# The second layer's modulation computed inside the first layer's attention

**Profile.** The page is one execution under the profiler, slowest core; times in us unless marked ns, Lnnn a source line. Parts: engine busy times, 40 slices in busy tenths (PEclk is TensorE's granted clock), DMA queues, the critical chain, the costliest instruction groups (busy, mean ns, idle before and its releaser), DMA issues. The chain is left out here.

```text
span 4179.3 us, 45236 instructions
## 1 busy us (share of the span) xinstructions
PE 2797.9 (67%) x15856; PEld 1170.4 (28%) x15856; DVE 2585.8 (62%) x5782; ACT 1215.1 (29%) x3912; POOL 1608.7 (38%) x1324
## 2 busy tenths in 40 slices
PE   3598967666566666657678867676676666666554
PEld 0255533322222222213221214433332222222111
DVE  1227358886766676678745445656887667676444
ACT  0112123332222322323332223522333223222222
POOL 0000024444444444445444441423544444444443
PEclk8799978887887788878899988888887878888777
DMA  9610079999999999999999995208999999999998
GB/s 400 244 41 15 1 313 412 416 412 421 421 418 420 415 416 418 421 418 411 414 421 420 420 420 201 79 25 349 415 418 404 419 420 414 419 419 415 420 419 338
DMA packets 212948, 1473.26 MB, mean 353 GB/s; under 512 B 28176, under 2 KB 30480, under 8 KB 45168
## 3 DMA queue, kind: packets, MB, share of 16 engines
q0 software_dynamic: 184320, 1342.26, 77.7%
q1 hardware_dynamic: 28400, 128.10, 7.8%
HBM read 1468.08 MB, written 2.20 MB: 352 GB/s over the span
## 5 line engine op out<-in xcount | busy, mean ns | idle before, releaser
L889 POOL DMA_INDIRECT peer_UV<-in_peer_uv,peer_experts x1280 | 1525.1, 1192 | 2384.1 <-PE peer_psY L1310 1602.3
L1310 PE MATMUL peer_psY<-peer_UV,peer_diag 64*64 64x512 f32 x10240 | 1651.3, 767 | 1114.6 <-ACT peer_diag L947 1074.2
L1185 DVE CUSTOM_DVE_ANT_0 peer_UV<-peer_UV,peer_h 128x1024 f32<-128x1024 f32 x1280 | 1564.8, 1224 | 1023.2 <-DMA peer_UV<-in_peer_uv,peer_experts 1020.5
L1310 PEld LDWEIGHTS peer_psY<-peer_UV,peer_diag 64*64 64x64 f32 x10240 | 382.2, 157 | 2188.8 <-ACT peer_diag L947 1735.0
L929 ACT ACTIVATE peer_act_out<-peer_dots 128x2 f32<-128x2 f32 x640 | 130.6, 204 | 2081.7 <-DVE peer_dots L1185 2081.7
L947 ACT ACTIVATE peer_diag<-all_fold,peer_wgt 128x64 f32<-128x64 f32 x1280 | 375.8, 340 | 20.9
L937 ACT ACTIVATE peer_wgt<-peer_act_out,peer_gate 128x1 f32<-128x1 f32 x1280 | 307.4, 287 | 21.5 <-ACT peer_act_out L929 0.2
L1240 PEld LDWEIGHTS peer_psq<-peer_hT,early_space 128*128 128x128 f32 x1536 | 193.1, 208 | 69.1 <-issue 57.9
L1240 PE MATMUL peer_psq<-peer_hT,early_space 128*128 128x128 f32 x1536 | 202.2, 294 | 10.4 <-DMA early_space<-in_peer_wq 8.6
L1240 PEld LDWEIGHTS peer_psq<-peer_hT,peer_wq 128*128 128x128 f32 x1024 | 132.1, 212 | 52.2 <-issue 39.6
L1240 PE MATMUL peer_psq<-peer_hT,peer_wq 128*128 128x128 f32 x1024 | 138.2, 299 | 12.0 <-DMA peer_wq<-in_peer_wq 10.8
(11 more groups left out here) (207 smaller groups left out, 2378.4 us busy)
## 6 DMA issues: line engine op xcount, KB each, us to landing
mod_W<-in_mod_wT SPq DMA_DIRECT2D x24, 2048.0 KB, 23.7
peer_UV<-in_peer_uv,peer_experts POOLq DMA_INDIRECT x1280, 11.1
peer_EW<-in_rg_w_inT SPq DMA_DIRECT2D x20, 512.0 KB, 8.0
early_space<-in_rg_w_inT SPq DMA_DIRECT2D x20, 512.0 KB, 3.5
early_space<-in_peer_wq SPq DMA_DIRECT2D x1, 7168.0 KB, 24.2
peer_wq<-in_peer_wq SPq DMA_DIRECT2D x1, 7168.0 KB, 25.1
ab_WA<-in_ab_w_in SPq DMA_DIRECT2D x1, 4096.0 KB, 17.6
ab_WB<-in_ab_w_in SPq DMA_DIRECT2D x1, 4096.0 KB, 27.3
```

What stands on the lines that cost most here:

```text
L889: pool.indirect_dma_start(UV[:, g % RING, :], None, uv_tab, bass.IndirectOffsetOnAxis(ap=experts[:, j % 2, s : s + 1], axis=0)).then_inc(u ...
L1185: nc.vector.tensor_tensor_reduce(UV[:, r, 0:D], UV[:, r, 0:D], h[:, j % 2, :], 1.0, 0.0, ALU.mult, ALU.add, dots[:, g % DOTS : g % DOTS + ...
L1310: ins = nc.tensor.matmul(psY[held, i, :], diag[rows, g % DIAGS, :], UV[rows, g % RING, D + PART * c : D + PART * c + PART], start=(hd == 0 ...
```

**Old kernel.**

| what | value |
| --- | --- |
| time, median of 3 | 4175.59 us (4174.41 to 4178.49) |
| profiled execution, its own time | 4181.05 us |
| its span | 4179.3 us |
| TensorE (PE) busy | 2797.9 us, 67% |
| VectorE (DVE) busy | 2585.8 us, 62% |
| HBM read | 1468.08 MB, 352 GB/s over the span |

**Computes.**

```python
silu_c = jax.nn.silu(c)
silu_cc = jax.nn.silu(c_ctx)
for layer in range(DEPTH):
    mod = (silu_c @ mod_w[layer] + mod_b[layer])[:, None, :]     # mod_w[layer]: (1024, 6144)
    modc = silu_cc @ mod_w[layer] + mod_b[layer]
    sh1, sc1, g1, sh2, sc2, g2 = jnp.split(mod, N_MOD, axis=-1)
    ...
    h = modulate(rmsnorm(x, norm1_g[layer]), sh1, sc1)
    ...
    y, yc = mixer_ab(...)        # layer 0: gMLP beside attention; layer 1: mixer_rglru(...)
    x = x + g1 * y
    x = x + g2 * peer_ffn(modulate(rmsnorm(x, norm2_g[layer]), sh2, sc2), ...)
```

**Patch.** The modulation stage handles the first layer alone (three turns in place of six). The second layer's modulation is done inside the attention loop of the first layer's mixer. Its weights come in 12 parts of 2 MB, four transfers each, two of the eight k blocks for four column blocks, and lie in the two halves of WB. The parts' matmuls stand behind every second attention unit on TensorE and accumulate in the fourth bank of MM, so that the weighed values of all units now use one bank (the third) in place of two. The bias takes the place of the cos and sin tables. VectorE adds it in three turns. sT, the conditioning vectors, is kept from the modulation stage on.

```diff
-    TURNS = 2 * 6 * D // (COLS * CW)
+TURNS = 6 * D // (COLS * CW)
...
+        bias = cos_sin[:].rearrange("p (t n) -> p t n", n=CW)
+        PARTS = 4
+        KP = DC // PARTS
+        NPART = TURNS * PARTS
+        W1 = WB[:].rearrange("p k n -> p (k n)").rearrange("p (b c k n) -> p b c k n", b=2, c=COLS, n=CW)
...
+        acc = MM[:, 3, :]
...
                 sp.dma_start(WA[:], io["ab_w_out"][0].rearrange("(c p) n -> p c n", p=P)).then_inc(wout_in, 16)
+                def load_part(n):
+                    t, q = n // PARTS, n % PARTS
+                    for c in range(COLS):
+                        src = io["mod_wT"][COLS * (TURNS + t) + c].rearrange("p (k n) -> p k n", k=DC)
+                        sp.dma_start(W1[:, n % 2, c, :, :], src[:, q * KP : (q + 1) * KP, :]).then_inc(w1_in[n % 2], 16)
+                sp.wait_ge(mm_ready, Q0 + QU)
+                for n in range(2):
+                    load_part(n)
+                sp.wait_ge(qk_done, QU)
+                b = io["mod_b"][1].rearrange("(t c n) -> c t n", c=COLS, n=CW)
+                for c in range(COLS):
+                    sp.dma_start(bias[held(c), :, :], b[c].partition_broadcast(2)).then_inc(bias1_in, 16)
                 sp.wait_ge(gm_done, NT)
                 load_rows(sp, io, mod_dram, rows, rows_in, 0, stream(0))
+                for n in range(2, NPART):
+                    sp.wait_ge(part_done, n - 1)
+                    load_part(n)
+                sp.wait_ge(mod_added, COLS * TURNS)
+                o = mod_dram[:, 1].rearrange("s j d -> s (j d)").rearrange("s (t c n) -> c s t n", c=COLS, n=CW)
+                for c in range(COLS):
+                    sp.dma_start(o[c], bias[held(c), :, :]).then_inc(mod_stored, 16)
+                sp.wait_ge(mod_stored, 16 * COLS)
...
+                def add_turn(t):
+                    dve.wait_ge(bias1_in, 16 * COLS)
+                    dve.wait_ge(part_done, PARTS * (t + 1))
+                    for c in range(COLS):
+                        nc.vector.tensor_tensor(bias[held(c), t, :], acc[held(c), :], bias[held(c), t, :], ALU.add).then_inc(
+                            mod_added, 1
+                        )
...
-                        nc.vector.tensor_copy(yA[:, j, t * P : (t + 1) * P], MM[:, 2 + par, 0:P]).then_inc(o_done, 1)
+                        nc.vector.tensor_copy(
+                            yA[:, j, t * P : (t + 1) * P], MM[:, 2, 0:P]
+                        ).then_inc(o_done, 1)
+                    for t in range(TURNS - 1):
+                        if u == 2 * PARTS * (t + 1) + 2:
+                            add_turn(t)
+                add_turn(TURNS - 1)
...
-                    if u >= 2:
-                        pe.wait_ge(o_done, u - 1)
+                    if u:
+                        pe.wait_ge(o_done, u)
...
+                def modulate(n):
+                    t, q = n // PARTS, n % PARTS
+                    pe.wait_ge(w1_in[n % 2], 16 * COLS * (n // 2 + 1))
+                    if q == 0 and t:
+                        pe.wait_ge(mod_added, COLS * t)
+                    for k in range(KP):
+                        for c in range(COLS):
+                            ins = nc.tensor.matmul(
+                                acc[held(c), :], sT[:, :, q * KP + k], W1[:, n % 2, c, k, :],
+                                start=(q == 0 and k == 0), stop=(q == PARTS - 1 and k == KP - 1),
+                            )
+                    ins.then_inc(part_done, 1)
...
                     if u >= 1:
                         weigh(u - 1)
+                    if u >= 2 and u % 2 == 0:
+                        modulate(u // 2 - 1)
```

More of the change, by code:

```diff
@@ L60, in stream, with held @@
     return (t + LT - CT) // LT
+CW = 512
+COLS = 4
+TURNS = 6 * D // (COLS * CW)
+def held(c):
+    return slice(32 * c, 32 * c + 2)
 class Steps:
@@ L114, in _, with modulation_stage @@
                     self.nc.clear_and_free_semaphores(self.sems)
-def modulation_stage(nc, io, mod_dram, X, x_in):
-    CW = 512
-    COLS = 4
-    TURNS = 2 * 6 * D // (COLS * CW)
+def modulation_stage(nc, io, mod_dram, X, x_in, sT):
     with ExitStack() as ctx:
@@ L133, in modulation_stage @@
         sg = m.sb("sg", [P, 2, DC])
-        sT = m.sb("sT", [P, 2, DC])
         W = m.sb("W", [P, 2, COLS, DC, CW])
@@ L142, in modulation_stage @@
         )
-        def held(c):
-            return slice(32 * c, 32 * c + 2)
         with nc.Block() as block:
@@ L160, in _ @@
                     if t == 0:
-                        b = io["mod_b"].rearrange("l n -> (l n)").rearrange("(t c n) -> c t n", c=COLS, n=CW)
+                        b = io["mod_b"][0].rearrange("(t c n) -> c t n", c=COLS, n=CW)
                         for c in range(COLS):
@@ L167, in _ @@
                 sp.wait_ge(added, COLS * TURNS)
-                out = mod_dram.rearrange("s l j d -> s (l j d)").rearrange("s (t c n) -> c s t n", c=COLS, n=CW)
+                out = mod_dram[:, 0].rearrange("s j d -> s (j d)").rearrange("s (t c n) -> c s t n", c=COLS, n=CW)
                 for c in range(COLS):
@@ L282, in tensor, with mixer_ab_stage @@
             ins.then_inc(self.tr_ready, 1)
-def mixer_ab_stage(nc, io, mod_dram, X, x_in, ident, ones, eps, rows, rows_in):
+def mixer_ab_stage(nc, io, mod_dram, X, x_in, ident, ones, eps, rows, rows_in, sT):
     SC = float(HD) ** -0.5
@@ L312, in mixer_ab_stage @@
         tmp = t12[:, :, :].rearrange("p a b -> p (a b)")[:, 0:512]
-        cos, sin = m.sb("cos", [P, TOK]), m.sb("sin", [P, TOK])
+        cos_sin = m.sb("cos_sin", [P, TURNS * CW])
+        cos, sin = cos_sin[:, 0:TOK], cos_sin[:, TOK : 2 * TOK]
+        bias = cos_sin[:].rearrange("p (t n) -> p t n", n=CW)
[3 more added lines that the diff above has]
+        W1 = WB[:].rearrange("p k n -> p (k n)").rearrange("p (b c k n) -> p b c k n", b=2, c=COLS, n=CW)
         rotm = m.sb("rotm", [P, P])
@@ L337, in mixer_ab_stage @@
             for x in ("sc_ready", "nm_ready", "p_ready", "pn_ready", "ptr_ready", "pt_ready", "o_ready", "o_done")
+        )
+        w1_in = [m.sem(f"w1_in{b}") for b in range(2)]
+        bias1_in, part_done, mod_added, mod_stored = (
+            m.sem(x) for x in ("bias1_in", "part_done", "mod_added", "mod_stored")
         )
@@ L358, in _ @@
                 for dst, src in (
-                    (cos[:], io["cos"]), (sin[:], io["sin"]), (rotm[:], io["rotm"]), (wsT[:], io["wsT"]),
+                    (cos, io["cos"]), (sin, io["sin"]), (rotm[:], io["rotm"]), (wsT[:], io["wsT"]),
                     (bsb[:].rearrange("p g q -> p (g q)"), bs_row.partition_broadcast(P)),
@@ L643, in weigh @@
                     pe.wait_ge(pt_ready, u + 1)
-                    if u >= 2:
-                        pe.wait_ge(o_done, u - 1)
+                    if u:
+                        pe.wait_ge(o_done, u)
                     for k in range(nk // P):
                         ins = nc.tensor.matmul(
-                            MM[:, 2 + par, 0:P], vS[:, k, kv * HD : (kv + 1) * HD], probT[par][:, k, :],
+                            MM[:, 2, 0:P], vS[:, k, kv * HD : (kv + 1) * HD], probT[par][:, k, :],
                             start=(k == 0), stop=(k == nk // P - 1),
@@ L1705, in trunk @@
             x_in = [m_x.sem(f"x_in{t}") for t in range(NT)]
-            modulation_stage(nc, io, mod_dram, X, x_in)
-            mixer_ab_stage(nc, io, mod_dram, X, x_in, ident, ones, eps, rows, rows_in[0])
+            sT = m_x.sb("sT", [P, 2, DC])
+            modulation_stage(nc, io, mod_dram, X, x_in, sT)
+            mixer_ab_stage(nc, io, mod_dram, X, x_in, ident, ones, eps, rows, rows_in[0], sT)
         with ExitStack() as between:
```

**Outcome.** New time over old: 0.9914, so faster.

The changed kernel takes 4141.61 us (median of 4, 4139.2 to 4144.26) against 4177.04 us for the kernel before (median of 4): 35.4 us less. The ratio is 0.9914, 95% interval 0.9903 to 0.9926. The profiled execution took 4139.2 us with a span of 4137.4 us, the fastest of its four, while the profiled one of the kernel before (4181.05 us) was slower than its median; so the two profiles stand 41.9 us apart and the medians 35.4.

What follows compares the result with a forecast made beforehand. The prediction took the modulation stage to be bound by its weight transfers and attention by TensorE. Its terms, -65.9 + 22 + 1 + 2, gave -41 us, so 4135 us, with a range of 4125 to 4148.

Steps and rivals of the forecast that it cites:

- The stage is bound by transfers: Modulation stage, 70 to 140 us: DMA engines 0.90 busy at 382 GB/s, TensorE waiting 84.7 us in all for weights.
- 65.9 us off the path for the removed transfers: Modulation stage: 12 of 24 weight transfers, 25.2 MB, leave it; at 382 GB/s that saves 65.9 us.
- 22 us for the matmuls: Attention loop: half of the modulation's matmuls come on top of a full TensorE, 20 us by clock scaling, taken as 22.
- 2 us of waits for weights: Attention loop: few waits for the moved weights, perhaps 2 us, in the short context units.
- The strongest way to the other side: Attention loop: each of 12 parts waited for in full, 66 us exposed beside 22 of matmuls, 4198 us; chance of slower 0.02.
- 1 us for the two additions inside the loop: Attention loop, VectorE: four operations of 0.69 us, 2.8 us a time; part hides behind TensorE, so 1 us.
- Nothing for the single output bank: Attention loop: one bank for weighted values costs nothing, since transposes ahead in TensorE's order already wait for that copy.
- The third addition, beside the output projection: After the attention loop: this addition lies beside the output projection; no cost was entered in the sum.

Runs made afterwards that it cites:

- second profile: The changed kernel run again, unaltered, to get another profile: 4143.82 us against 4179.24 us for the kernel before, ratio 0.9918.

**Why the prediction was right.**

The main cause is the one foreseen. The modulation stage is bound by its weight transfers; half of them, 25.2 MB, went to a place where the DMA engines were idle; and what that place charges is mostly TensorE's time for the matmuls. The shortened stage is worth 63.0 us in the total: with the second layer's modulation left out altogether, the kernel took 4114.49 us against 4177.47 before. Doing it inside the attention loop costs 27.6 of them back: 4141.61 us against 4177.04 before, 35.4 us less. Forecast were 4135 us, 41 less; the range of 4125 to 4148 holds the result. "Loop" below is the time from the first transpose of attention to the start of the output projection, "first projection" the projection that follows the modulation stage.

- **The stage is bound by transfers: shown.** With 56 of its 192 matmuls left out and all transfers kept, the old kernel took 4176.0 us against 4177.47, and its last modulation matmul still started at 138.9 us (138.1 before). The stage moved 422 to 428 GB/s until its last transfer. The Trainium skill's page "DMA: Bandwidth & Descriptors", Specifications, puts the fabric's ceiling at 435 GB/s; the trace lies 2 to 3% below it, which agrees. No run here shows what sets the limit.
- **65.9 us off the path for the removed transfers: too large by about 4, and two things that were not in the sum gave 3 back.** The rate of 382 GB/s was taken over a stretch that held the tail of the stage, where only 100 GB/s moved for 12 us. At the 422 to 428 GB/s of the stretches ahead of the tail, 25.2 MB take 59 to 60 us. The last modulation matmul in fact moved forward by 60.4 to 61.8 us in the six profiles with the short stage. From it to the first projection the traces show 32.7 us before and 29.3 after. Of these 3.4 us, 2.6 lie between the end of the last addition and the first load of the next stage: 6.07 us in both profiles with the long stage, 3.47 to 3.49 in the six with the short one. There the modulation is stored. The four stores, which hold half as much after, take 594 to 769 ns each to issue before and 256 to 265 ns after; that they are the cause was not tested by itself. Most of the rest is in three groups of transposes ahead of the first projection, 1.97 us each before and 1.97, 1.59 and 1.09 us after; these vary from profile to profile. Together the first projection starts 65.2 us earlier (63.0 to 65.2 in the six profiles), so the term came out by luck, of two errors.
- **22 us for the matmuls: right.** They are 22.8 us busy in the changed kernel. Independently, the loop with the matmuls but without the two additions takes 92.7 us, and with neither 71.2: 21.5 us. The prediction's own scaling gave 20, from the granted clock of one stretch (0.74); the mean durations of one matmul, 726 ns in the stage and 592 ns in the loop, turn its 27.0 us into 22.0.
- **2 us of waits for weights: none.** The moved matmuls have no idle time before them. With ten of the twelve parts not loaded at all, the loop took 99.8 us, against 99.3 and 97.4 with them. The strongest way to the other side, in which every part is waited for, does not occur.
- **1 us for the two additions inside the loop: mis-sized, the step that failed.** "Part hides behind TensorE" was said without a look at what stands behind the additions on VectorE. The block of four additions, 2.83 us, stands ahead of a normalisation that TensorE's next transposes wait for, and 2.69 us of it are exposed, twice. With both blocks left out TensorE's waits for that normalisation fall from 9.4 to 4.0 us, by 5.4, and the loop shrinks from 99.3 us (97.4 in a second profile) to 92.7, by 4.7 to 6.6. In the medians of the total, 39.5 us below before in place of 35.4, it is 4.1. What lies between the loop's numbers and 5.4 goes with the granted clock. It was 0.50 just after the first block in one profile (351.5 to 353 us), where the next two groups of matmuls took 1.54 and 2.30 us in place of 0.88 and 1.50, and 1.00 in the other. And over the 10 us around the loop's start it was 0.65 in that other profile and 0.56 in the kernel without the additions.
- **Nothing for the single output bank: nearly right.** The loop takes 71.2 us with one bank and 70.4 with two. The argument that transposes always stand ahead of the matmuls that overwrite the bank fails for the last unit, which has none ahead, and it waits 0.48 us.
- **The third addition, beside the output projection: right.** The output projection's matmuls have no idle time before them in the changed kernel.

The terms as measured: -61.4 for the stage (76.7 in place of 138.1 us), -3.4 for what follows it, +21.5 matmuls, +6.6 additions, +0.8 bank, -35.9 us in all, against -35.4 in the medians. They are taken from different profiles. With the first two together anywhere from -63.0 to -65.2 and the additions from 4.7 to 6.6, the sum runs from -34.1 to -38.2, so its closeness is luck. So is a part of the forecast's: the 2 us of waits that never came cover about half of what the additions cost beyond 1 us.

In the first profile of the changed kernel the output projection starts 39.9 us earlier than before, because the first projection ran 3.5 us shorter than in the profile before (48.6 and 52.1 us); this is the stretch that varies between executions of one kernel. The kernel with ten parts not loaded shows the other case: its first projection took 51.9 us, its output projection starts 36.1 us earlier, and that execution took 4145.04 us, 36.0 less than the profiled one before. That the unprofiled executions of the changed kernel differ in just that stretch is likely but was not seen.

**What to carry to other kernels.**

When a stage is bound by its transfers, look for a later stage whose DMA engines are idle and whose buffers are dead. What the move costs is then the compute that comes along, priced at the engine that is full there; the transfers themselves cost nothing here. A short block on an engine with idle time is not free if it stands in one piece ahead of something that the full engine waits for: read the order of its work. Putting the block's instructions one by one between others may hide them; no run here tried it. And take a transfer rate from stretches that hold no tail.

**What the hardware showed.**

Four matmuls that share TensorE by groups of columns take little more than one. The moved work is 96 matmuls of 512 columns, 22.8 us busy, so each four take 0.95 us. The output projection's 96 matmuls of 512 columns with full weights are 86.5 us busy in the same trace (the two groups below), 0.90 us each.

```profile
L737 PE MATMUL ab_TR<-ab_WA,ab_uT 128*128 128x512 f32 x96 | 43.3, 593 | 0.0
L737 PE MATMUL ab_TR<-ab_WA,ab_hT 128*128 128x512 f32 x96 | 43.2, 592 | 0.0
```

```profile
356.00:358.00 2.00, 2.00 (x12) 2.00 (x11) 0.22 (x2) 1.68 (x3) 0.00 (x0) 0.50 0.00 0
```
